# The front of a transformer block's kernel: modulation sums shared between two engines, gate rows by a ones product, and a new order of loads

**Profile.** The page is one execution under the profiler, slowest core; times in us unless marked ns, Lnnn a source line. Parts: engine busy times, 40 slices in busy tenths (PEclk is TensorE's granted clock), DMA queues, the critical chain, the costliest instruction groups (busy, mean ns, idle before and its releaser), DMA issues.

```text
span 2042.5 us, 23547 instructions
## 1 busy us (share of the span) xinstructions
PE 1903.9 (93%) x9301; PEld 1573.6 (77%) x9301; DVE 1518.3 (74%) x1663; ACT 1240.5 (61%) x1467; POOL 43.6 (2%) x62
## 2 busy tenths in 40 slices
PE   3889899989989999899699999999999999999997
PEld 2676799878778888677578888788888888888775
DVE  6774798646655554566589888898989889898985
ACT  3343456545554443555367777777777777777764
POOL 1000000000000000000120000000000000000100
PEclk9999899989999999899899999999999999999998
DMA  9574675575345555343289999999999999999992
GB/s 351 202 256 145 206 227 187 186 195 177 123 153 187 177 187 201 105 145 122 98 338 378 385 370 367 383 363 382 376 385 375 367 383 363 385 377 386 367 344 107
DMA packets 198712, 551.94 MB, mean 270 GB/s; under 512 B 8723, under 2 KB 44563, under 8 KB 198465
## 3 DMA queue, kind: packets, MB, share of 16 engines
q1 hardware_dynamic: 193568, 532.58, 71.6%
q0 software_dynamic: 4352, 16.52, 2.5%
q10 hardware_dynamic: 672, 1.25, 0.2%
HBM read 542.43 MB, written 12.08 MB: 271 GB/s over the span
## 4 chain that ended last, share of the span: by engine, by line
PE 59%; DVE 18%; DMA 14%; ACT 7%; issue 3%; SPq 0%; ACTq 0%; DVEq 0%
PE main L520 53%; DMA raw<-in_moe_w 11%; DVE wlo L1679 10%; ACT whi L1316 3%; PE X L520 2%; PE Y L520 2%; DMA raw<-in_w_in 1%; DVE work L1702 1%; PE Y L1025 1%; DMA raw<-in_ada_w 1%; DVE gl L2138 1%; DVE al L1670 1%; ACT xn L1347 1%; DMA raw<-in_w_out 0%; ACT gh L1577 0%
## 5 line engine op out<-in xcount | busy, mean ns | idle before, releaser
L1679 DVE TENSOR_TENSOR wlo<-raw,whi 128x1024 fp32r<-128x1024 f32 x946 | 1112.4, 1225 | 258.7 <-ACT whi L1316 254.8
L1316 ACT ACTIVATE whi<-raw 128x1024 fp32r<-128x1024 f32 x946 | 947.2, 1053 | 493.5 <-PE main L520 237.8
L520 PE MATMUL main<-whi,al 128*128 128x512 f32 x1504 | 600.7, 399 | 43.1 <-DVE wlo L1679 17.0
L520 PE MATMUL main<-wlo,ah 128*128 128x512 f32 x1504 | 591.4, 393 | 0.0
L520 PE MATMUL main<-whi,ah 128*128 128x512 f32 x1504 | 591.3, 393 | 0.0
L520 PEld LDWEIGHTS main<-whi,al 128*128 128x128 f32 x1504 | 286.0, 190 | 118.3 <-issue 34.6
L520 PEld LDWEIGHTS main<-whi,ah 128*128 128x128 f32 x1504 | 285.8, 190 | 61.5
L520 PEld LDWEIGHTS main<-wlo,ah 128*128 128x128 f32 x1504 | 286.5, 190 | 56.8
L520 PE MATMUL main<-whi,gl 128*128 128x512 f32 x560 | 219.7, 392 | 0.0
L520 PE MATMUL main<-whi,gh 128*128 128x512 f32 x560 | 218.2, 390 | 0.0
L520 PE MATMUL main<-wlo,gh 128*128 128x512 f32 x560 | 217.9, 389 | 0.0
(11 more groups left out here) (268 smaller groups left out, 1260.0 us busy)
## 6 DMA issues: line engine op xcount, KB each, us to landing
raw<-in_moe_w SPq DMA_DIRECT2D x338, 1024.0 KB, 7.4
raw<-in_dense_w SPq DMA_DIRECT2D x42, 1024.0 KB, 5.0
raw<-in_w_in SPq DMA_DIRECT2D x40, 1024.0 KB, 5.2
raw<-in_ada_w SPq DMA_DIRECT2D x24, 1024.0 KB, 7.3
raw<-in_w_up SPq DMA_DIRECT2D x22, 1024.0 KB, 5.3
raw<-in_w_down SPq DMA_DIRECT2D x11, 1024.0 KB, 4.9
raw<-in_w_o SPq DMA_DIRECT2D x8, 1024.0 KB, 5.1
raw<-in_ple_gate_w SPq DMA_DIRECT2D x8, 1024.0 KB, 5.1
```

Of the source, the lines that this page charges most:

```text
L520: ins = nc.tensor.matmul(out, lhsT, rhs, start=start, stop=stop)
L1316: fn(whi[:, s, half], raw[:, r, half], ACT.Copy).then_inc(sem, 1)
L1679: last = V.tensor_tensor(wlo[:, s, half], raw[:, r, half], whi[:, s, half].bitcast(F32), ALU.subtract)
```

**Timings so far.**

| what | us |
|---|---|
| three runs | 2041.54, 2042.54, 2042.84 |
| the profiled execution's own time | 2044.27 |
| its span | 2042.5 |
| TensorE busy (share of the span) | 1903.9 (93%) |
| VectorE busy | 1518.3 (74%) |
| ScalarE busy | 1240.5 (61%) |
| TensorE busy in 0 to 40 / 40 to 80 / 80 to 120 / 120 to 160 | 13.22 / 28.30 / 38.28 / 35.67 |
| TensorE busy in 160 to 200 / 200 to 240 / 240 to 280 | 39.06 / 34.70 / 38.09 |
| rate of the DMA engines in 0 to 20 / 20 to 40 / 40 to 60 / 60 to 80 | 338 / 396 / 301 / 183 GB/s |
| TensorE's longest waits in 0 to 420: for the first normalised rows | 14.0 |
| for the split activations of the first projection | 7.2 |
| for VectorE's normalised rows of q and k (L1754, `qk_rows`) | 5.5 |
| for ScalarE's copy of the turned probabilities (L1423): two waits, the longer | 5.2, 4.3 |
| median time from issue to landing of a 1 MB unit of `w_in`, whole run | 5.2 |

**Task.**

```python
c_act = jax.nn.silu(c)                              # (1, 1024)
mod = c_act @ ada_w[l] + ada_b[l]                   # (1024 x 6144): six pieces of 1024
shift1, scale1, gate1, shift2, scale2, gate2 = jnp.split(mod, 6, axis=-1)
h = rms_norm(x, norm1_g[l]) * (1 + scale1) + shift1
z = h @ w_in[l]
q, k, v, p, g_attn, g_pool = jnp.split(z, split_at, axis=-1)
q = rms_norm(heads(q), q_norm_g[l]); k = rms_norm(heads(k), k_norm_g[l])
attn = moba_attention(q, k, heads(v), rel_bias)     # softmax(q k + bias of the distance) v
pool = multiscale_pool(p) @ pool_w[l] * pool_scale[l]
merged = sigmoid(g_attn) * (attn @ w_branch_attn[l]) + sigmoid(g_pool) * (pool @ w_branch_pool[l])
x = x + gate1 * (merged @ w_out[l])
h2 = rms_norm(x, norm2_g[l]) * (1 + scale2) + shift2
u = causal_dwconv(h2 @ w_up[l], conv_w[l], conv_b[l])
x = x + gate2 * ((silu(u_g) * u_v) @ w_down[l])
```

**Modification.**

- Pieces 0 and 1: of each `ada` unit, VectorE now sums only the first half (two operations), and TensorE takes the other half with eight products straight from `raw` against a column of `c_act` (`mod_cols`), in columns beside those of `mod_turn`; `modulation` adds the five groups of columns. A slot is free when both engines have used it.
- The attention bias is turned between the projections of q and k, in the banks X and Y (two fills), in place of four fills of the small banks after k; `qk_rows` is done in two calls around its copies.
- Gate rows (pieces 2 and 5): a product of a 128 x 128 block of ones with `mod_part` gives the row on all partitions at once; VectorE adds the bias, which a DMA has put into `gate_row`. The `mod_turn` and `modulation` of pieces 2 and 5 fall away.
- The stream: piece 3's units are spread as 1, 1, 2, 0 over the four gate projections, piece 4's as two in the last of them and two among the units of `w_out`; the first units of the second and the third gate projection no longer have an `ada` unit just ahead of them.
- `mod_turn(3)` and `mod_turn(4)` move behind `gate_rows(0)` and behind the `w_out` product.
- The loads of `p`, the router and the rest of the constants, and the gather of the bias, are issued later, the gather when unit 8 has landed.

```diff
     for j in range(PAIRS):
-        for kh in range(2):
-            u += [("in", 4 + j, kh), ("ada", 3 + j // 2, 2 * (j % 2) + kh)]
+        mine = [("ada", 3, t) for t in ((0,), (1,), (2, 3), ())[j]] + [("ada", 4, t) for t in range(2 * (j == 3))]
+        u += [("in", 4 + j, 0), mine[0], ("in", 4 + j, 1)] + mine[1:]
     u += [("ba", 0), ("bp", 0), ("ba", 1), ("bp", 1)]
-    u += [("out", n, kh) for n in range(2) for kh in range(2)]
+    u += [("out", 0, 0), ("out", 0, 1), ("ada", 4, 2), ("out", 1, 0), ("ada", 4, 3), ("out", 1, 1)]
     for j in range(FB0 // 2):
...
-        mod_part = [wk({1: 16896, 3: 11776}.get(pc, 17920), D) for pc in range(6)]
+        mod_part = [wk({1: 16896, 3: 11776, 4: 5120}.get(pc, 17920), D) for pc in range(6)]
         pp = wk(ARENA - TT * D, TT, D)
...
         cact_ready, gemv_step = sem("cact_ready"), sem("gemv_step")
+        gemv_cols, gate_bias = sem("gemv_cols"), sem("gate_bias")
         acol_ready = signal("acol_ready", [(0,), (1,)])
...
+        def summed_steps(units_done):
+
+            return 2 * min(units_done, 8) + 4 * max(units_done - 8, 0)
+
         def kn(w, kh, n):
...
-            def mod_turn(pc):
-
-                o = bank_open(pe, ("mod", pc))
-                pe.wait_ge(gemv_step, 16 * (pc + 1))
+            def mod_turn(pc, o=None):
+
+                o = bank_open(pe, ("mod", pc)) if o is None else o
+                pe.wait_ge(gemv_step, summed_steps(4 * (pc + 1)))
                 for c in range(KD):
...
+            def mod_cols(pc, t, o):
+
+                m = 4 * pc + t
+                if m == 0:
+                    pe.wait_ge(cact_ready, 1)
+                pe.wait_ge(raw_loaded[at_unit["ada", pc, t] % RAW], 16 * (at_unit["ada", pc, t] // RAW + 1))
+                w = raw[:, at_unit["ada", pc, t] % RAW, D:2 * D]
+                for c in range(KD):
+                    last = mm(o[:, (t + 1) * KD + c:(t + 1) * KD + c + 1], w[:, c * P:(c + 1) * P],
+                              cact[:, 2 * t + 1:2 * t + 2], start=True, stop=True)
+                last.then_inc(gemv_cols, 1)
+
             def gate_rows(g):
-                moved(pe, "mod", 2 + 3 * g)
+                pe.wait_ge(gemv_step, summed_steps(12 if g == 0 else 24))
                 for n in range(2):
                     o = bank_open(pe, ("grow", g, n))
-                    for c in range(4):
-                        s = modc[:, (2 + 3 * g) * KD + 4 * n + c:(2 + 3 * g) * KD + 4 * n + c + 1]
-                        last = mm(o[:, c * P:(c + 1) * P], s.broadcast_to([P, P]), ident, start=True, stop=True)
-                    bank_full(last, ("grow", g, n))
+                    bank_full(mm(o[:, :], ones[:, :], mod_part[2 + 3 * g][:, n * 512:(n + 1) * 512], start=True, stop=True),
+                              ("grow", g, n))
...
             where[("relv",)][2] = 0
+            mods = [bank_open(pe, ("mod", pc)) for pc in range(2)]
+            for t in range(4):
+                mod_cols(0, t, mods[0])
+            mod_turn(0, mods[0])
             norm_turn(0)
             where[("norm", 0, 0)][2] = where[("norm", 0, 1)][2] = 0
-            mod_turn(0)
-            mod_turn(1)
+            for t in range(4):
+                mod_cols(1, t, mods[1])
+            mod_turn(1, mods[1])
             where[("mod", 0)][2] = where[("mod", 1)][2] = 0
...
             project(("in", 0), ("q", 0), ("norm", 0))
+            pe.wait_ge(loaded["relrev"], 16)
+            for n, b in ((0, X), (1, Y)):
+                o = bank_open(pe, ("bias", n), b)
+                for i in range(2):
+                    last = mm(o[:, 512 * i:512 * i + 512], anti, relrev[:, 4 * n + 2 * i:4 * n + 2 * i + 2, :], start=True, stop=True)
+                bank_full(last, ("bias", n))
             project(("in", 1), ("k", 0))
-            pe.wait_ge(loaded["relrev"], 16)
-            for n in range(4):
-                o = bank_open(pe, ("bias", n))
-                bank_full(mm(o[:, :], anti, relrev[:, 2 * n:2 * n + 2, :], start=True, stop=True), ("bias", n))
             qk_turn(0, 0)
...
                 project(("in", 4 + j), ("gate", j))
-                if j in (0, 2):
-                    mod_turn(2 + j // 2)
                 prob_turn(j)
...
             gate_rows(0)
+            mod_turn(3)
...
                 free_direct(2)
-            mod_turn(4)
             for q, b in ((0, X), (1, Y)):
...
             out_rows(("out",), ("out", 0), ("merged", 0))
+            mod_turn(4)
             norm_turn(1)
...
                     free_units()
-                if j == 5:
-                    mod_turn(5)
                 if j == 8:
...
                     elif old in ada_no:
-                        sp.wait_ge(gemv_step, 4 * (ada_no[old] + 1))
+                        sp.wait_ge(gemv_step, summed_steps(ada_no[old] + 1))
+                        if old[1] < 2:
+                            sp.wait_ge(gemv_cols, ada_no[old] + 1)
                     else:
...
         def _(pool):
+            def bias_row(pc):
+                row = a["vector_rows"][VROWS["ada_b"][0] + pc * KD:VROWS["ada_b"][0] + (pc + 1) * KD, :]
+                return bass.AP(tensor=row.tensor, offset=row.offset, ap=[[0, P], [1, D]])
+
             pool.dma_start(relw[0:BUCKETS, :], a["rel_bias"]).then_inc(loaded["rel"], 16)
             pool.dma_start(relsel[0:BUCKETS + 1, :], a["shape_buckets"]).then_inc(loaded["rel"], 16)
-            for l in range(2):
-                pool.dma_start(psrc[:, l], a["p_2"][l, 0].rearrange("(t p) d -> p t d", p=P)).then_inc(loaded["p"], 16)
-            pool.dma_start(router[:, :, :], a["router_w_2"][0].rearrange("(k p) e -> p k e", p=P)).then_inc(loaded["router"], 16)
             moved(pool, "relv")
...
             rows = bass.AP(tensor=rel_dram.tensor, offset=rel_dram.offset, ap=[[1, P], [RELV, HEADS], [1, S]])
+            pool.wait_ge(raw_loaded[0], 16 * 3)
             pool.dma_start(relrev, rows).then_inc(loaded["relrev"], 16)
+            pool.dma_start(router[:, :, :], a["router_w_2"][0].rearrange("(k p) e -> p k e", p=P)).then_inc(loaded["router"], 16)
+            for l in range(2):
+                pool.dma_start(psrc[:, l], a["p_2"][l, 0].rearrange("(t p) d -> p t d", p=P)).then_inc(loaded["p"], 16)
             pool.dma_start(consts[:, C_GE:], a["shape_consts"][:, C_GE:]).then_inc(loaded["consts"], 16)
+            moved(pool, "score", 0, PAIRS - 1)
+            pool.dma_start(gate_row, bias_row(2)).then_inc(gate_bias, 16)
+            pool.wait_ge(*h_ready.after(1, TT - 1))
+            pool.dma_start(gate_row, bias_row(5)).then_inc(gate_bias, 16)
             pool_steps = [0]
...
             split_to(3)
+            qk_stats(0)
             act.wait_ge(loaded["router"], 16)
             fn(rh, router[:, :, :], ACT.Copy).then_inc(router_hi, 1)
-
-
-            qk_stats(0)
             for tt in range(TT):
...
                 fn(gate[:, :, :], gate[:, :, :], ACT.Sigmoid).then_inc(*sig_ready.mark(n))
-            for n in range(2):
-                copy_out(("grow", 0, n), gate_row[:, n * 512:(n + 1) * 512])
             for q in range(4):
...
                 fn(gh[:, 2 * j:2 * j + 2, :], prod, ACT.Copy).then_inc(*turn_his.mark("g", 0, j))
-                if j == 8:
-                    for n in range(2):
-                        copy_out(("grow", 1, n), gate_row[:, n * 512:(n + 1) * 512])
...
                     if pc in (2, 4, 5):
-                        b, n, _ = where[("mod", {2: 0, 4: 2, 5: 4}[pc])]
+                        b, n, _ = where[{2: ("mod", 0), 4: ("poolT",), 5: ("grow", 0, 1)}[pc]]
                         dve.wait_ge(filled[b], n)
-                for k in range(2):
+                for k in range(1 if pc < 2 else 2):
                     for half in range(2):
-                        step, cut = 4 * m + 2 * k + half, slice(half * 512, (half + 1) * 512)
+                        step, cut = summed_steps(m) + 2 * k + half, slice(half * 512, (half + 1) * 512)
                         w, c = raw[:, at % RAW, k * D:(k + 1) * D][:, cut], cact[:, 2 * t + k:2 * t + k + 1]
...
                 o = result(dve, ("mod", pc))
-                read_out(V.tensor_tensor(modc[:, pc * KD:(pc + 1) * KD], o[:, 0:KD], cols("ada_b", pc * KD, KD), ALU.add),
+                part = o[:, 0:KD]
+                if pc < 2:
+                    part = stat[:, 192:192 + KD]
+                    then(V.reduce_sum(part, o[:, 0:5 * KD].rearrange("p (t c) -> p c t", c=KD), AX))
+                read_out(V.tensor_tensor(modc[:, pc * KD:(pc + 1) * KD], part, cols("ada_b", pc * KD, KD), ALU.add),
                          ("mod", pc))
...
-            def qk_rows(l):
-
-                for w in range(2):
+            def qk_rows(l, ws=range(2)):
+
+                for w in ws:
                     for tt in range(TT):
...
             dve.wait_ge(cact_ready, 1)
-            gemv_to(2)
+            gemv_to(1)
             o = result(dve, ("relv",))
```

(48 more changed lines are left out.)

**Predicted.** In block 0's front no one engine is always the limit; TensorE's work plus its gaps sets the end. Terms: 6 + 5 + 3 + 3.5 - 2 = 15.5 us gained, so 2027 us, range 2014 to 2038.

**Outcome.** The edit hardly moved the run time (+0.47%).

The changed kernel takes 2052.62 us (median of 10 runs, 2045.52 to 2056.26) against 2041.43 us for the kernel before, run beside it (10 runs, 2036.14 to 2043.11): ratio 1.0047, 95% interval 1.0034 to 1.0061. That is slower by 0.47% (9.6 us by the ratio, 11.2 by the medians), where 15.5 us less than the 2042.54 us of the first three runs was forecast.

The account below looks back on a forecast made before the run.

Parts of the forecast that it names:

- the term for the start: Block 0's start, up to the first projection: begins near 40.5 us instead of 46.24, 6 us gained.
- the other case: Start: TensorE slow throughout, first projection near 53 us, `w_out` loses 8 us, 2049 us; slower by over 0.2%: 0.06.
- the other part of the term: Start: about 2.7 MB of loads go behind the first `w_in` unit, some 7 us at 396 GB/s.
- a term of the sum that was too small: `w_out` stage: two units' sums among the splits and a later second `w_out` unit, 2 us lost.
- The bias products' wait: Bias products in block 0's front: their 5.46 us wait for VectorE goes, X and Y being free; 5 us gained.
- The wait for the turned probabilities: Turned probabilities, held up 4.3 us by a late `w_in` unit, now first in its burst: 3 us gained.
- Two column sums dropped: Two column sums of 1.84 us fall away where TensorE is busy: 3.5 us gained.

**Why the prediction was wrong.**

The forecast was 2027 us, in a range of 2014 to 2038, and 2052.62 us was measured. The step that failed is in the term for the start. Of the eight sets of one-column products that TensorE takes over, one for each unit of modulation weights, the prediction said: "I expect the first one or two at the slow pace and the rest at the fast one". The start was to be 6 us shorter and was 5.8 us longer. The prediction named the other case, TensorE at the slow pace throughout, first product near 53 us and 8 us lost at `w_out`, and gave being slower by over 0.2% a chance of 0.06; 52.02 us and 8.4 us were measured.

**Main cause.** The sharing of the modulation sums gives TensorE eight sets of one-column products ahead of the first projection. They took 3.43 us each, at 1.2 GHz, and TensorE stayed at that level through 37 us of unbroken work, all but 3.7 us of it on such products. Taking only the sharing out of the changed kernel brought it from 2052.6 to 2037.2 us; adding only the sharing to the kernel before took it from 2040.6 to 2046.3 us. And with the sharing left in but each of its products given 128 equal columns in place of one, the second four sets ran at 1.9 us each, the first projection began at 40.75 us, and the whole took 2037.5 us. So the level of the clock was the miss, and it is worth 11.3 us at the first product.

**At the fast pace the sharing wins nothing that was measured.** That 40.75 us lies within 0.3 us of the forecast is in part luck. The forecast let the halved sums on VectorE bring the start forward. With all the sums on VectorE and the rest as changed, the first projection began at 39.56 us, earlier than with any shared version, and the whole took the same 2037.2 us. What shortens the start is the other part of the term, the loads of 2.7 MB that go later: the first unit of `w_in` then landed at 30.15 us, 38.84 before. VectorE by itself had the eight units summed at 31.9 us, so there was little left to win. Where TensorE had its share and the fast pace, that unit landed at 33.2 us and both engines waited for it. One profile of each doesn't say how much of this later landing comes from the sharing, as in that execution the very first load was 1.9 us later, too.

**Second cause, a term of the sum that was too small.** Two `ada` units (modulation weights) among the loads of `w_out` were put at 2 us lost, for VectorE's 5 us of sums and a later landing together. The stage lengthened from 31.85 to 40.24 us, and with the old order of the stream put back it took 32.4 us, the whole 9.5 us less. The sums were not what cost: VectorE was idle again before both splits. What was priced too low is the landing. The four slots come free together there, so four loads are issued in one burst, and the unit that is needed last went from second to fourth: it landed 13.22 us after its issue, 8.51 us with the old order.

**The smaller terms.**

- The bias products' wait was put at 5 us gained; the stretch from the first product to the v projection shortened by 4.0 us, with a new wait of 3.5 us for a split at its end.
- The wait for the turned probabilities was to lose 3 us because its `w_in` unit was "now first in its burst". That was misread. The unit behind which ScalarE makes its copy was the fourth load of the burst and is the third now; its time to landing fell from 12.98 to 10.64 us, the wait from 4.3 to 3.2 us, and the stretch by 1.2 us. Against the old order in the otherwise changed kernel, where that wait was 6.0 us, the new one is worth 2.8 us.
- Two column sums dropped (pieces 2 and 5) were put at 3.5 us. The one of piece 2 lay at 123.98 us, just ahead of that same wait, whose end the landing of the `w_in` unit sets, so leaving it out shortens nothing. From 131.7 us to the first `w_out` product nothing was gained (79.06 and 79.16 us), although the sum of piece 4 also moved out of this stretch: TensorE now waits 1.1 us for VectorE's merged rows, and its granted clock was at half until about 138.4 us, in place of 135.8 us. In `w_up` and `w_down`, where the sum of piece 5 lay, the stretch is 4.7 us shorter. Part of that is the clock: the granted clock was at half for the first 5.8 us of the stretch before, and for its first 2.8 us after.

**What stays open.** Block 0 ends 4.4 us later, the medians differ by 11.2 us. Blocks 1 and 2, whose work is unchanged, took 7.0 us more in the one profiled pair. With the sharing alone they took 6.8 us less than in the kernel before, while block 0 ended 3.7 us later. One profile of each kernel doesn't tell a cost that is carried over from the scatter of executions, which is some 10 us for one kernel. The ten times of the changed kernel fall into two groups, four from 2045.5 to 2047.1 us and six from 2052.5 to 2056.3 us, and the profiled one, 2055.7 us, is of the upper group. Whether TensorE ran part of the start at the fast pace in the four, as it did in two other kernels' traces (in one of them the first product came 3.1 us earlier by it), no trace shows.

**What to carry to other kernels.**

- Work that is moved to another engine helps only where the first engine is what is waited for. Here the sums on VectorE alone were done within 2 us of the landing of the next unit, so there was little to win; and with TensorE at its slow pace as the second user of each slot, the first `w_in` load was issued at 34.20 in place of 23.94 us.
- Products of one column, however densely they follow each other, are priced here at the slow level, unless rows of the same stretch show otherwise: a duration out of a busy stretch must not be taken to one where TensorE does nothing but such products.
- Where the weight loads bound the pace, try giving each product more columns, as long as they cost nothing: at 128 columns the time of a set nearly halved, at 256 the columns themselves ate it up.
- Before a side load goes into a weight stream, look up which loads are issued in one burst there. Two more ahead of the awaited unit took its landing from 8.51 to 13.22 us, some 2.4 us for each 1 MB, though the engine that uses them had time to spare.

**What the runs showed of the hardware.**

- TensorE worked from 10.2 to 47.8 us at 1.2 GHz on one-column float32 products (16 instructions in 3.43 to 3.55 us), with two turns of 128 columns (3.7 us) among them. In two other traces it ran at 2.4 GHz for a few microseconds behind those turns (64 instructions in 10.54 us), and fell back among one-column products. In the 17 us of one-column products ahead of the turns it stayed slow in all three. With 128 columns in each of the shared products the pace doubled after about 14 us of the span and stayed until TensorE stood idle at 33.2 us (1.84 to 1.94 us for the 16 instructions of a sum).
- The Trainium skill's page "TensorE: Matmul & The Clock Gate", section "What's actually happening", has the slow state as the default and activity as what lifts it, and that fits these rows. Its table in "Why this matters for your kernels" asks that TensorE be kept busy without a break to reach the full rate. Here the trace differs: busy without a break was not enough, and the measurement decides.
- The granted clock reads 1.00 in the whole of that slow stretch, and first shows 0.50 after a fast one: it doesn't show the level of a kernel's first microseconds. The durations of equal instructions do.
- The fast level that the 128-column products had reached was lost again in the 7.5 us until the first projection: its first eleven products came 0.43 us apart, and those after 45.5 us 0.23 us apart. An early fast level was worth its time in the sums themselves and nothing beyond.
